# Four u_b places, x in whole blocks, earlier gates and weight blocks loaded in pairs

## The chip, the cores and the metric

The kernel runs on the eight cores of one Trainium2 chip. The time is that of the slowest core, in microseconds of device time, as the median of several runs. One more execution was recorded by the hardware profiler; all rows below are from it.

## What is computed

One inference step of a hybrid decoder layer in float32: a pooling branch (u_a, gate_a), a gated linear recurrence (u_b, gate_b), merge gates (m_a, m_b), one output projection and a LayerNorm. Cut to what matters here:

```
proj = x @ w_in                       # (tokens, 2048) x (2048, 10240)
u_a, gate_a, u_b, gate_b, m_a, m_b = split(proj)
diff = causal means of u_a over 2, 4, 8, 16 rows, minus u_a
y_a  = (diff @ pool_w) * pool_scale * silu(gate_a)
xc   = conv_b + sum over k < 4 of u_b[t - 3 + k] * conv_w[k]
r, i = sigmoid(xc @ lru_wa + lru_ba), sigmoid(xc @ lru_wx + lru_bx)   # 16 blocks of 128
log_a = -8 * r * softplus(-lru_L);  a = exp(log_a)
h    = scan of a * h + sqrt(-expm1(2 * log_a)) * (i * xc)
y_b  = h * silu(gate_b)
merged = sigmoid(m_a + b0) * (y_a @ w_proj_a) + sigmoid(m_b + b1) * (y_b @ w_proj_b)
y    = layernorm(2 ** 0.25 * x + merged @ w_out)
```

There are 512 prompt tokens and 8 samples of 8 new tokens with stored states.

## The kernel before

Every core reads all weights. Cores 0 to 6 have the role LONG: 64 tokens of the prompt each, and the 448 ahead of them, over which the core computes u_b and the recurrence itself, so that no core waits for another. Core 7 has the role SHORT: the first 64 tokens and the 64 sample tokens.

**u_b** goes by 16 tiles n of 128 channels, each in 8 ticks (u_b n.0 to n.7). A tick on LONG is two k tiles of three matmuls (high part of the weight by high and low part of x, low part of the weight by the high part of x; L531 to L533), 48 for a tile. The weights of a tile are two blocks of 512 KB, half a tile each. ScalarE (ACT) makes the high part of a block (L662), VectorE (DVE) the low part (L810), and x is split in the same way at the start. Behind each tile ACT copies u_b out of PSUM (L686), DVE runs the four taps of the convolution (L856, L859), ACT and DVE split the result (L696, L868), PE multiplies it by the gate weights (gates n, six matmuls, L543 to L545), and ACT and DVE go through the recurrence (L703 to L716, L875 to L922) to y_b.

**Rows** are the other products. A row block is 512 KB of weights, 256 of the 2048 inputs by 512 output columns, and four matmul records of the trace on LONG (L588; L583 for u_a). On LONG they come as a batch behind each u_b tile, on SHORT behind each half tile. The last 64 blocks are those of proj_b, which need y_b, and of out.

**The plan.** The class `Plan` writes the order of all steps out: `todo` holds the row units in the order of `FIRST` and `BETWEEN`, a count of rows is dealt to every batch so that `LEFT` remain behind the last u_b tile beside those of `LAST`, and gates n−1 stand behind tick 7 of tile n. `follow` hangs the work of ACT, DVE and POOL behind steps of that list by ticks (`CONV`, `CONV_SPLIT`, `RECUR`).

**The stream.** SP issues all weight loads in one queue, in the order in which PE uses the blocks, 248 blocks with those of x (L480 x, L482 u_b, L484 rows). A load waits until its place is free. There are 20 places on LONG: a ring of `UB_RAW` = 3 for u_b and one of 17 for rows (3 and 15 on SHORT). Twelve tail places lie over the split x and come free when the last u_b tile is over (eight of them when its first half is). Where a load has to wait, the queue behind it waits too.

Of the kernel before, what the change touches and what calls it, by code (L numbers as in the profile page):

```python
# [23 lines left out]
P = 128  # L24
# [22 lines left out]
HIST_PARTS = UB_TICKS  # L47
# [4 lines left out]
UB_RAW, UB_HI, AHEAD = 3, 2, 6  # L52
# [21 lines left out]
           *(("proj_b", p, 0) for p in range(PANELS))]  # L74
LAST = [("proj_b", p, 1) for p in range(PANELS)] + [("out", p, 0) for p in range(PANELS)]

GATES = 7
CONV, CONV_SPLIT = (0, 0, 0, 0), 3
# [16 lines left out]
class Plan:  # L95
# [3 lines left out]
    def __init__(self, r):  # L99
# [3 lines left out]
        self.at, self.due, self.todo, self.tick_end = {}, [], [], []  # L103
        for unit in FIRST + BETWEEN:
            self.unit(unit)
        done = 0
        every = self.r.batch
        ticks, blocks = DT * UB_TICKS - ROWS_FROM, sum(s[0] == "row" for s in self.todo) - LEFT
        for n in range(DT):
            for t in range(UB_TICKS):  # L110
                if t % (UB_TICKS // UB_PARTS) == 0:
                    self.block(("u_b", n, t * UB_PARTS // UB_TICKS))
                if n == 0 and r.older:
                    self.block(("x_hist", t))
# [16 lines left out]
        self.todo.sort(key=lambda x: 0 if x[0] == "mix" or x[2] != "out" else 3 if x[3] >= 2 else 1 if x[4] < OUT_EARLY else 2)  # L131
        for t in range(GATES + 10):
            if t == GATES:
                self.step(("gates", DT - 1))
            for _ in range(TAIL_ROWS.get(t, 0)):
                self.row()
            self.tick_end.append(len(self.steps) - 1)
        while self.todo:
            self.row()
        self.tasks_first = self.tick_end[TASKS_FIRST]  # L140
# [12 lines left out]
    def turn_due(self):  # L153

        while self.due and self.due[0][0] <= 0:
# [42 lines left out]
    def ranks(self):  # L198
# [11 lines left out]
        self.is_split = [b[0] == "u_b" and not self.r.raw_ub or b[0] == "x_hist" or b[0] == "row" and b[1] in self.r.split_kinds for b in self.blocks]  # L210
# [7 lines left out]
        raw, before = self.places(("u_b", "row", "x_hist"), {"u_b": ub, "row": rows, "x_hist": rows})  # L218
# [13 lines left out]
        self.raw, self.raw_before, streamed, self.raw_count = raw, before, {}, {}  # L232
        for j in range(n):
            streamed[raw[j]] = self.raw_count[j] = streamed.get(raw[j], 0) + 1

        begins = {j: i for j, i in first.items()} | {j: self.at["u_b", 0, b[1]] for j, b in enumerate(self.blocks) if b[0] == "x_hist"}
# [21 lines left out]
    def follow(self):  # L258
# [57 lines left out]
LONG = Role("long", SEQ - OWN, HIST + 1, 0, True, False, (), 0, 17, 12, UB_TICKS)  # L316
SHORT = Role("short", 0, 0, 8, False, True, ON_X, 7, 15, 3, UB_TICKS // 2)
# [28 lines left out]
def allocate(nc, ctx, r, raw):  # L346
# [53 lines left out]
    "x_hi x_lo hi_ready dve_lo block_used small_hi small_lo "  # L400
# [34 lines left out]
def own_piece(block):  # L435

    each = HIST_PARTS // OWN_PARTS
    return block[1] // each if block[0] == "x_hist" and block[1] % each == 0 else None
# [13 lines left out]
BIAS_WITH = 6  # L452


def sync_program(sp, nc, r, b, plan, s, io, landed):
# [5 lines left out]
    for j, block in enumerate(plan.blocks):  # L461
# [3 lines left out]
        if own_piece(block) is not None:  # L465
            x_own(own_piece(block))
# [3 lines left out]
        if plan.raw[j] == WARM_SLOT and plan.raw_count[j] == 1:  # L470
            sp.wait_ge(s.warm, 1)
            sp.wait_ge(s.table_loaded, 1)
        before = plan.raw_before[j]
        if before is not None and plan.blocks[before][0] == "x_hist":
            wait_lo(sp, plan, s, before)
        elif before is not None:
            sp.wait_ge(s.block_used, plan.done[before])
        raw = raw_block(b, plan, j)
        if kind == "x_hist":
# [827 lines left out]
```

## Time and profile before

| | us |
|---|---|
| median of 3 runs | 472.82 (472.76 to 473.91) |
| the profiled execution, its own time | 474.74 |
| its span, core 0 (slowest) | 472.9 |
| spans of cores 1 to 6 (LONG) | 470.8, 471.5, 471.5, 469.7, 471.8, 466.8 |
| span of core 7 (SHORT) | 466.1 |
| TensorE busy on core 0 | 429.0 (91%) |
| VectorE, ScalarE, GpSimd busy | 242.5, 183.3, 29.5 |
| moved by core 0 | 138.06 MB, 292 GB/s on the mean |

The span runs from the first to the last instruction of a core. A busy time says little on its own here: the stages of the kernel have different limits, so the chain of waits (which follows the end back to what released it) and the windows (busy time of each engine in a stretch, with the rate of the transfers) have to be read together.

### The profile page before, as it was taken

The page shows a single profiled execution, that of the slowest core. Times are in us where ns is not written, and L with a number is a line of the kernel's source. Part 1 is how long each engine was busy: PE and PEld are TensorE (multiplying, and loading weights), DVE is VectorE, ACT ScalarE, POOL GpSimd, SP SyncE. Part 2 cuts the span into 40 slices and gives each one's busy share as a digit, 9 for nine tenths or more (in the row PEclk, how much of TensorE's full clock was granted, in tenths as well). Part 3 has the DMA queues.
Part 4 walks back from the last instruction along what each step waited for, and adds up shares of the span by engine and source line. Part 5 has one row for each costly group of instructions (what it writes and reads, how often), then busy time and mean ns, then how long its engine had stood idle before and what let it go on. Part 6 is the DMA issues. An engine that isn't in the chain of part 4 may idle for free.

```text
span 472.9 us, 5093 instructions; the slowest of 8 cores (466.1 to 472.9 us)
## 1 busy us (share of the span) xinstructions
PE 429.0 (91%) x1780; PEld 237.7 (50%) x1780; DVE 242.5 (51%) x373; ACT 183.3 (39%) x248; POOL 29.5 (6%) x60
## 2 busy tenths in 40 slices
PE   6879999999999999999999999999999995895650
PEld 2647365384848483746565564748374722231100
DVE  2645164081837446636645765546564568622124
ACT  3630254212653625544636273563446265210000
POOL 0010101001000000010000001010101000010002
PEclk9888999999999999999999999999999999798995
DMA  7999999939698999999989899999999999999942
GB/s 185 322 330 322 325 325 326 315 117 307 223 301 285 286 316 264 328 334 325 328 254 329 274 322 334 293 302 301 347 298 304 336 340 318 304 319 314 316 161 49
DMA packets 41043, 138.06 MB, mean 292 GB/s; under 512 B 4851, under 2 KB 7651, under 8 KB 40690
## 3 DMA queue, kind: packets, MB, share of 16 engines
q1 hardware_dynamic: 37762, 132.66, 87.4%
q10 hardware_dynamic: 2912, 3.32, 2.4%
q0 software_dynamic: 336, 1.67, 1.4%
q8 instruction: 17, 0.28, 0.2%
q14 instruction: 16, 0.13, 0.1%
HBM read 137.01 MB, written 0.62 MB: 291 GB/s over the span
## 4 chain that ended last, share of the span: by engine, by line
PE 76%; DMA 13%; DVE 4%; SPq 2%; ACT 2%; issue 1%; POOL 0%; DVEq 0%; ACTq 0%
PE ps L588 28%; PE ps L531 13%; PE ps L532 12%; PE ps L533 12%; PE ps L583 6%; DMA sb_all_raw<-row_w 5%; DMA sb_long_tail_raw<-row_w 4%; DMA sb_all_raw<-ub_w 4%; PE ps L544 1%; PE ps L543 1%; PE ps L545 1%; SPq L480 1%; DVE sb_long_z L1068 1%; DVE sb_long_z L1067 1%; PE ps L598 1%
## 5 line engine op out<-in xcount | busy, mean ns | idle before, releaser
L531 PE MATMUL ps<-sb_long_x_s,sb_long_hi 128*128 128x512 f32 x256 | 105.6, 412 | 8.4 <-DVE sb_long_x_s L810 5.8
L532 PE MATMUL ps<-sb_long_x_s,sb_long_hi 128*128 128x512 f32 x256 | 102.8, 402 | 0.0
L533 PE MATMUL ps<-sb_long_x_s,sb_long_lo 128*128 128x512 f32 x256 | 102.7, 401 | 0.0
L588 PE MATMUL ps<-sb_all_raw,sb_long_x_own 128*64 128x512 f32 x448 | 100.3, 595 | 0.0
L810 DVE TENSOR_TENSOR sb_long_lo<-sb_all_raw,sb_long_hi 128x1024 fp32r<-128x1024 f32 x32 | 39.1, 1222 | 90.4 <-ACT sb_long_hi L662 90.4
L531 PEld LDWEIGHTS ps<-sb_long_x_s,sb_long_hi 128*128 128x128 f32 x256 | 49.2, 192 | 32.3 <-issue 9.2
L662 ACT ACTIVATE sb_long_hi<-sb_all_raw 128x1024 fp32r<-128x1024 f32 x32 | 33.8, 1057 | 72.9 <-DMA sb_all_raw<-ub_w 72.9
L588 PEld LDWEIGHTS ps<-sb_all_raw,sb_long_x_own 128*64 128x64 f32 x448 | 31.6, 137 | 58.9 <-issue 58.5
L533 PEld LDWEIGHTS ps<-sb_long_x_s,sb_long_lo 128*128 128x128 f32 x256 | 49.1, 192 | 12.0
L532 PEld LDWEIGHTS ps<-sb_long_x_s,sb_long_hi 128*128 128x128 f32 x256 | 49.3, 193 | 11.6 <-issue 0.5
L724 ACT ACTIVATE sb_long_low<-ps 64x512 f32<-64x512 f32 x22 | 13.1, 594 | 79.5 <-PE ps L588 79.4
L859 DVE SCALAR_TENSOR_TENSOR sb_long_conv_x<-sb_long_conv_ext,sb_long_params,sb_long_conv_x 128x512 f32<-128x512 f32 x48 | 36.1, 752 | 1.7
L1075 POOL TENSOR_TENSOR sb_long_small_lo<-sb_long_small_raw,sb_long_small_hi 128x256 fp32r<-128x256 f32 x16 | 17.3, 1079 | 269.8 <-ACT sb_long_small_hi L678 269.8
L974 DVE TENSOR_TENSOR sb_long_val<-ps,sb_long_low 64x512 f32<-64x512 f32 x18 | 12.3, 682 | 35.9 <-ACT sb_long_low L724 35.8
L583 PE MATMUL ps<-sb_all_raw,sb_long_x_own 128*80 128x512 f32 x64 | 27.9, 594 | 0.0
L588 PE MATMUL ps<-sb_all_raw,sb_long_m_s 128*64 128x512 f32 x80 | 20.1, 639 | 6.3 <-DMA sb_all_raw<-row_w 6.2
L696 ACT ACTIVATE sb_long_conv_x_hi<-sb_long_conv_x 128x512 fp32r<-128x512 f32 x16 | 10.1, 631 | 37.2 <-DVE sb_long_conv_x L859 37.2
L678 ACT ACTIVATE sb_long_small_hi<-sb_long_small_raw 128x256 fp32r<-128x256 f32 x16 | 6.6, 411 | 37.4 <-PE ps L545 37.4
L935 DVE SCALAR_TENSOR_TENSOR sb_long_val<-sb_long_z,ps 64x512 f32<-64x512 f32 x4 | 2.7, 679 | 35.1 <-PE ps L588 35.1
L716 ACT ACT_TABLE_LOAD x16 | 20.5, 1283 | 0.3
L915 DVE TENSOR_TENSOR_SCAN sb_long_root<-sb_long_decay,sb_long_gx 128x512 f32<-128x512 f32 x16 | 20.0, 1249 | 0.5
L588 PE MATMUL ps<-sb_all_raw,sb_long_yb_s 128*64 128x512 f32 x88 | 19.5, 594 | 0.0
(107 smaller groups left out, 417.6 us busy)
## 6 DMA issues: line engine op xcount, KB each, us to landing
sb_all_raw<-row_w SPq DMA_DIRECT2D x186, 512.0 KB, 12.2
sb_all_raw<-ub_w SPq DMA_DIRECT2D x32, 512.0 KB, 11.0
sb_long_tail_raw<-row_w SPq DMA_DIRECT2D x22, 512.0 KB, 18.9
sb_all_raw<-long_x_hist SPq DMA_DIRECT2D x8, 432.0 KB, 10.7
sb_long_small_raw<-lru_w ACTq DMA_DIRECT2D x16, 128.0 KB, 7.3
sb_long_bias<-b_merge SPq DMA_DIRECT2D x8, 256.0 KB, 12.7
sb_long_pool_w<-pool_w ACTq DMA_DIRECT2D x1, 1024.0 KB, 11.6
sb_long_x_own<-long_x_own SPq DMA_DIRECT2D x4, 160.0 KB, 9.5
```

Source lines behind the costliest of these rows:

```text
L531: pe.matmul(out, hi, b.x_s[:, k, 0:r.u], start=k == 0, stop=False)
L532: pe.matmul(out, hi, b.x_s[:, k, r.u:], start=False, stop=False)
L533: ins = pe.matmul(out, lo, b.x_s[:, k, 0:r.u], start=False, stop=k == DT - 1)
L583: ins = pe.matmul(bank[0:r.xo], b.x_own[:, k, :], w, start=first and a == 0, stop=last and a == 1)
L588: ins = pe.matmul(out, x, w, start=begin, stop=end)
L662: act.activation(dst, src, ACT.Copy).then_inc(s.hi_ready, 1)
L716: act.activation(b.root[:, :], b.half[:, :], ACT.Sqrt, scale=0.25).then_inc(s.root_ready, 1)
L724: act.activation(b.low[:, :], ps[OWN:P, BANK_ROW[u % 2], :], ACT.Copy).then_inc(s.row_low, 1)
L810: dve.tensor_tensor(dst, src, f32(hi), ALU.subtract).then_inc(s.dve_lo, 1)
L859: ins = dve.scalar_tensor_tensor(out=b.conv_x[:, :], in0=b.conv_ext[:, k:k + X], scalar=col(CONV_W + k * DT), in1=b.conv_x[:, :], op0=ALU. ...
L915: dve.tensor_tensor_scan(b.root[:, :], b.decay[:, :], b.gx[:, :], 0.0, ALU.mult, ALU.add).then_inc(s.h_ready, 1)
L1075: pool.tensor_tensor(b.small_lo[:, :], b.small_raw[:, :], f32(b.small_hi[:, :]), ALU.subtract).then_inc(s.small_lo, 1)
```

## The change

- `UB_RAW` goes from 3 to 4, and the ring of rows from 17 to 16 (SHORT: 15 to 14).
- x comes in 8 whole blocks of 512 KB instead of 8 of 432 KB and 4 of 160 KB. POOL copies the part that the rows read out of the landed blocks, and reports it by `x_kept`. Three small loads move from ACT's queue to SP's.
- The weights lie in memory so that two neighbouring blocks are 8 KB in a row per partition. Two blocks that also have neighbouring places are loaded together (1 MB, one signal for both): 15 u_b tiles and 72 pairs of rows. Such a load is issued when both places are free. The blocks of proj_b and out, and u_b tile 0, still are single loads of 512 KB, now as 4 KB pieces that lie 8 KB apart.
- On LONG, gates n−1 stand behind tick 1 of tile n (gates 0 behind 1.3), and what follows them moves with them. The convolution stands among the rows right behind the tile. The units come in the order `LONG_UNITS`; five more row blocks stand ahead of the end of the last u_b tile (one of them in the first batch). Behind it six rows come ahead of gates 15.
- On SHORT, gates n−1 stand behind the rows of the half tile instead of ahead of them.
- A bias is loaded only to the partitions that read it (128 KB instead of 256 on LONG).

The diff, cut to its core:

```diff
-UB_RAW, UB_HI, AHEAD = 3, 2, 6
+UB_RAW, UB_HI, AHEAD = 4, 2, 6
...
+LONG_UNITS = [("gate_b", 0, 0), ("gate_b", 1, 0), ("u_a", 0, 0), ("u_a", 1, 0), ("gate_a", 0, 0), ("gate_a", 1, 0), ("mix", 0, 0), ("gate_b", 2, 0), ("mix", 1, 0),
...
+IN_PAIRS = ("u_a", "gate_a", "gate_b", "m_a", "m_b", "proj_a")
...
+GATES_AT = {(1, 3): 0} | {(n + 1, 1): n for n in range(1, DT - 1)}
+WITH_N = {"small_hi": -3, "small_load": -1, "copy_ub": 0, "conv": 0.12, "conv_split": 0.36, "gate_tanh": 2, "decay_parts": 2, "gated": 2, "less": 3, "root": 3,
...
+LAST_BURST = 6
+LONG_LEFT = 3
...
+def landed_wait(engine, plan, landed, j):
+
+    j = plan.lead.get(j, j)
+    engine.wait_ge(landed[plan.raw[j]], 16 * plan.raw_count[j])
...
                 self.step(("u_b", n, t))
-                if n and t == GATES:
+                if edges and (n, t) in GATES_AT:
+                    self.step(("gates", GATES_AT[n, t]))
...
+                    for i in range(LAST_BURST if edges and n == DT - 1 else upto - done):
+                        self.row()
...
+                if n and t == GATES and not edges:
                     self.step(("gates", n - 1))
...
+        self.lead, self.twin = {}, {}
+        for j, b in enumerate(self.blocks):
+            if b[0] == "u_b" and b[1] and b[2] == 0:
+                other = self.at["block", "u_b", b[1], 1]
+            elif b[0] == "row" and b[1] in IN_PAIRS and b[3] % 2 == 0:
+                other = self.at["block", "row", b[1], b[2], b[3] + 1]
+            else:
+                continue
+            if raw[other] == raw[j] + 1 and raw[other] < self.r.ring:
+                self.lead[other], self.twin[j] = j, other
...
-LONG = Role("long", SEQ - OWN, HIST + 1, 0, True, False, (), 0, 17, 12, UB_TICKS)
-SHORT = Role("short", 0, 0, 8, False, True, ON_X, 7, 15, 3, UB_TICKS // 2)
+LONG = Role("long", SEQ - OWN, HIST + 1, 0, True, False, (), 0, 16, 12, UB_TICKS)
+SHORT = Role("short", 0, 0, 8, False, True, ON_X, 7, 14, 3, UB_TICKS // 2)
...
+        twin = plan.twin.get(j)
+        for k in (() if j in plan.lead else (j,) if twin is None else (j, twin)):
...
+            before = plan.raw_before[k]
+            if before is not None and plan.blocks[before][0] == "x":
+                wait_lo(sp, plan, s, before)
+                sp.wait_ge(s.x_kept, plan.blocks[before][1] + 1)
+            elif before is not None:
+                sp.wait_ge(s.block_used, plan.done[before])
...
-            sp.dma_start(raw, io["row_w"][row_offset(*which)]).then_inc(landed[plan.raw[j]], 16)
+            of = io["row_w"][row_offset(*which) // 2]
+            half = which[2] % 2 * HALF
+            if twin is not None:
+                sp.dma_start(both, of).then_inc(landed[plan.raw[j]], 16)
+            elif j not in plan.lead:
+                sp.dma_start(raw, of[:, half:half + HALF]).then_inc(landed[plan.raw[j]], 16)
...
-                sp.dma_start(b.bias[:, m % 2, :], io["b_merge"][m].partition_broadcast(P)).then_inc(s.bias_landed, 16)
+                lanes = slice(OWN, P) if r.halves else slice(0, r.tok)
+                sp.dma_start(b.bias[lanes, m % 2, :], io["b_merge"][m].partition_broadcast(lanes.stop - lanes.start)).then_inc(s.bias_landed, 16)
...
+        pool.tensor_copy(b.x_own[:, part * X_K:(part + 1) * X_K, :], x_block(raw_block(b, plan, j))[:, :, r.older:]).then_inc(s.x_kept, 1)
...
-        return w.reshape(k, 2, P, n, PANEL).transpose(3, 0, 2, 1, 4).reshape(n * k, P, HALF)
+        return w.reshape(k // 2, 2, 2, P, n, PANEL).transpose(4, 0, 3, 1, 2, 5).reshape(n * k // 2, P, 2 * HALF)
```

What stands in the queues at three places follows; a row names the line, the operation, the tile written and the one read, and its shape, and xN counts equal instructions in a row.

**SP on LONG, the last loads.** `ub_w` is u_b, `row_w` rows; `sb_all_raw` are the places of the rings, `sb_long_tail_raw` the tail places. Before, from the two loads of u_b 14 on:

```order
L482 DMA sb_all_raw<-ub_w 128x1024 x2
L484 DMA sb_all_raw<-row_w 128x1024 x4
L490 DMA sb_long_bias<-b_merge 128x512
L484 DMA sb_all_raw<-row_w 128x1024 x6
L482 DMA sb_all_raw<-ub_w 128x1024 x2
L484 DMA sb_all_raw<-row_w 128x1024 x17
L484 DMA sb_long_tail_raw<-row_w 128x1024 x12
L484 DMA sb_all_raw<-row_w 128x1024 x20
L484 DMA sb_long_tail_raw<-row_w 128x1024 x10
```

And now, from the batch ahead of the pair of u_b 14 on:

```order
L557 DMA sb_all_raw<-row_w 128x2048 x4
L566 DMA sb_long_bias<-b_merge 64x512
L550 DMA sb_all_raw<-ub_w 128x2048
L559 DMA sb_all_raw<-row_w 128x1024 x10
L550 DMA sb_all_raw<-ub_w 128x2048
L559 DMA sb_all_raw<-row_w 128x1024 x16
L559 DMA sb_long_tail_raw<-row_w 128x1024 x12
L559 DMA sb_all_raw<-row_w 128x1024 x20
L559 DMA sb_long_tail_raw<-row_w 128x1024 x6
```

Each u_b tile is one load, and 16 + 12 + 20 + 6 = 54 row blocks stand behind the last one instead of 17 + 12 + 20 + 10 = 59.

**SP on LONG, the first loads**, from u_b 0's second half on. Before:

```order
L482 DMA sb_all_raw<-ub_w 128x1024
L459 DMA sb_long_x_own<-long_x_own 128x320
L480 DMA sb_all_raw<-long_x_hist 128x864 x2
L459 DMA sb_long_x_own<-long_x_own 128x320
L480 DMA sb_all_raw<-long_x_hist 128x864 x2
L484 DMA sb_all_raw<-row_w 128x1024 x3
L482 DMA sb_all_raw<-ub_w 128x1024 x2
```

Now, from the last of the small loads on:

```order
L547 DMA sb_long_keep<-long_keep 128x8
L543 DMA sb_all_raw<-long_x 128x1024
L552 DMA sb_all_raw<-ub_w 128x1024
L543 DMA sb_all_raw<-long_x 128x1024 x4
L557 DMA sb_all_raw<-row_w 128x2048 x2
L550 DMA sb_all_raw<-ub_w 128x2048
```

Ahead of u_b 1 there are four row blocks in two loads instead of three in three, and u_b 1 comes whole.

**PE on LONG, around gates 1.** Before, from the last matmul of u_b 2 on (L583 is the batch, L633 a transposition):

```order
L533 MATMUL ps<-sb_long_x_s,sb_long_lo 128x512
L543 MATMUL ps<-sb_long_conv_x_hi,sb_long_small_hi 128x512
L544 MATMUL ps<-sb_long_conv_x_lo,sb_long_small_hi 128x512
L545 MATMUL ps<-sb_long_conv_x_hi,sb_long_small_lo 128x512
L543 MATMUL ps<-sb_long_conv_x_hi,sb_long_small_hi 128x512
L544 MATMUL ps<-sb_long_conv_x_lo,sb_long_small_hi 128x512
L545 MATMUL ps<-sb_long_conv_x_hi,sb_long_small_lo 128x512
L633 MATMUL ps<-sb_long_ident,sb_long_gate_tok 128x64 x4
L583 MATMUL ps<-sb_all_raw,sb_long_x_own 80x512 x20
L531 MATMUL ps<-sb_long_x_s,sb_long_hi 128x512
```

Now the same gates 1, with the last two matmuls of u_b 2's tick 1 ahead of them:

```order
L607 MATMUL ps<-sb_long_x_s,sb_long_hi 128x512
L608 MATMUL ps<-sb_long_x_s,sb_long_lo 128x512
L618 MATMUL ps<-sb_long_conv_x_hi,sb_long_small_hi 128x512
L619 MATMUL ps<-sb_long_conv_x_lo,sb_long_small_hi 128x512
L620 MATMUL ps<-sb_long_conv_x_hi,sb_long_small_lo 128x512
L618 MATMUL ps<-sb_long_conv_x_hi,sb_long_small_hi 128x512
L619 MATMUL ps<-sb_long_conv_x_lo,sb_long_small_hi 128x512
L620 MATMUL ps<-sb_long_conv_x_hi,sb_long_small_lo 128x512
L606 MATMUL ps<-sb_long_x_s,sb_long_hi 128x512
L607 MATMUL ps<-sb_long_x_s,sb_long_hi 128x512
```

The gates of a tile have gone from behind the 48 matmuls of the next tile to behind the first 12 of them.

## Rows read from the trace of the kernel before

**Rows 1.** The cores: span and mean granted clock.

```profile
core 0: 472.9 us, clock 0.964
core 7: 466.1 us, clock 0.955
```

**Rows 2.** Chain of waits, core 0: start us, us, what (x: instructions).

```profile
332.39 9.59 PE ps L588 x44
354.77 8.73 PE ps L588 x40
376.31 6.18 PE ps L588 x28
...
407.40 24.91 DMA sb_all_raw<-row_w
...
437.79 18.48 DMA sb_long_tail_raw<-row_w
456.40 1.09 PE ps L588 x4
```

**Rows 3.** Windows, core 0: us, PE, PEld, DVE, ACT, POOL busy, clock, DMA share, GB/s.

```profile
20.00:33.20 13.20, 8.80 (x36) 5.13 (x36) 6.32 (x10) 5.36 (x9) 0.86 (x1) 0.98 1.00 329
310.00:332.00 22.00, 22.00 (x98) 12.96 (x97) 10.81 (x16) 11.49 (x15) 1.32 (x3) 1.00 0.98 302
348.00:352.00 4.00, 4.00 (x19) 3.23 (x18) 1.44 (x3) 0.60 (x2) 0.00 (x0) 1.00 0.83 271
348.20:456.30 108.10, 89.62 (x377) 36.45 (x375) 50.24 (x78) 31.28 (x46) 6.22 (x13) 0.95 0.97 312
376.30:456.30 80.00, 61.52 (x255) 18.57 (x254) 34.75 (x55) 21.34 (x32) 4.28 (x10) 0.94 0.98 315
380.00:390.00 10.00, 9.33 (x44) 2.87 (x40) 6.46 (x11) 7.41 (x10) 0.22 (x1) 1.00 1.03 345
420.00:430.00 10.00, 7.64 (x36) 2.19 (x32) 2.05 (x3) 0.59 (x1) 0.53 (x1) 1.00 1.02 263
```

**Rows 4.** SP, core 0: waits (total us, times, longest), then its timeline.

```profile
SPq L482 <- PE ps L533: 153.2, 15, 15.0
SPq L484 <- PE ps L588: 91.6, 75, 5.3
...
336.38 11.75 SPq L482 DMA_DIRECT2D sb_all_raw<-ub_w  x2
348.18 17.14 SPq L484 DMA_DIRECT2D sb_all_raw<-row_w  x17
```

**Rows 5.** Chain of waits, core 0, the head.

```profile
13.21 17.56 DMA sb_all_raw<-ub_w
...
33.24 0.80 PE ps L531
```

**Rows 6.** Instructions by line, core 0: shapes, count, busy us, mean ns, idle before.

```profile
L859 DVE SCALAR_TENSOR_TENSOR sb_long_conv_x<-sb_long_conv_ext,sb_long_params,sb_long_conv_x 128x512 f32<-128x512 f32 x48 | 36.1, 752 | 1.7
L1075 POOL TENSOR_TENSOR sb_long_small_lo<-sb_long_small_raw,sb_long_small_hi 128x256 fp32r<-128x256 f32 x16 | 17.3, 1079 | 269.8 <-ACT sb_long_small_hi L678 269.8
L868 DVE TENSOR_TENSOR sb_long_conv_x_lo<-sb_long_conv_x,sb_long_conv_x_hi 128x512 fp32r<-128x512 f32 x16 | 11.0, 685 | 0.1
L696 ACT ACTIVATE sb_long_conv_x_hi<-sb_long_conv_x 128x512 fp32r<-128x512 f32 x16 | 10.1, 631 | 37.2 <-DVE sb_long_conv_x L859 37.2
L686 ACT ACTIVATE sb_long_conv_ext<-ps 128x512 f32<-128x512 f32 x16 | 9.5, 592 | 0.3 <-issue 0.3
L856 DVE TENSOR_SCALAR sb_long_conv_x<-sb_long_conv_ext,sb_long_params 128x512 f32<-128x512 f32 x16 | 8.7, 547 | 2.1
```

**Rows 7.** Core 7 (SHORT): a PE wait and window 60 to 345; its last rows.

```profile
PEld ps L543 <- DVE sb_short_conv_x_lo L868: 14.8, 8, 2.9
...
60.00:345.00 285.00, 271.68 (x1364) 216.62 (x1363) 212.17 (x372) 191.67 (x279) 36.76 (x99) 0.99 0.99 324
...
405.41 48.08 PE ps L588 x112
```

More of the change, by code:

```diff
@@ L102, in __init__ @@
         self.mixing, self.mix_in, self.at_edges = None, {}, self.r.halves
[L103 to L104 removed]
+        self.at, self.due, self.todo, self.marks = {}, [], [], []
+        for unit in LONG_UNITS if r.halves else FIRST + BETWEEN:
             self.unit(unit)
         done = 0
[L107 to L108 removed]
+        every, edges = r.batch, self.at_edges
+        ticks, blocks = DT * UB_TICKS - ROWS_FROM, sum(s[0] == "row" for s in self.todo) - (LONG_LEFT if edges else LEFT)
         for n in range(DT):
@@ L151, in step, with mark, reached, pair_last @@
                 self.turn_due()
-    def turn_due(self):
-        while self.due and self.due[0][0] <= 0:
+    def mark(self, tick):
+        self.marks.append((tick, len(self.steps) - 1))
+    def reached(self, tick):
+        return max(i for at, i in self.marks if at <= tick + 1e-6)
+    def pair_last(self):
+        last = [s for s in self.todo if s[0] == "row" and self.units[s[1]][::2] == ("proj_b", 1)]
+        order = sorted(last, key=lambda s: (s[3] // 2, s[4], s[3]))
+        first = self.todo.index(last[0])
+        self.todo[first:first + len(last)] = order
+    def turn_due(self, now=False):
+        while self.due and (now or self.due[0][0] <= 0):
             turn = self.due.pop(0)[1]
@@ L209, in ranks @@
         self.done = {j: k + 1 for k, j in enumerate(order)}
-        self.is_split = [b[0] == "u_b" and not self.r.raw_ub or b[0] == "x_hist" or b[0] == "row" and b[1] in self.r.split_kinds for b in self.blocks]
+        self.is_split = [b[0] == "u_b" and not self.r.raw_ub or b[0] == "x" or b[0] == "row" and b[1] in self.r.split_kinds for b in self.blocks]
         split_rows = [j for j, b in enumerate(self.blocks) if b[0] == "row" and self.is_split[j]]
@@ L217, in ranks @@
         ub, rows = list(range(UB_RAW)), list(range(UB_RAW, self.r.ring))
-        raw, before = self.places(("u_b", "row", "x_hist"), {"u_b": ub, "row": rows, "x_hist": rows})
+        raw, before = self.places(("u_b", "row", "x"), {"u_b": ub, "row": rows, "x": rows})
         *_, half, last_ub = (j for j, b in enumerate(self.blocks) if b[0] == "u_b")
@@ L432, in lo_block, with x_block @@
     return b.lo[:, plan.raw[j], :]
-def own_piece(block):
-    each = HIST_PARTS // OWN_PARTS
-    return block[1] // each if block[0] == "x_hist" and block[1] % each == 0 else None
+def x_block(raw):
+    return raw.rearrange("p (k n) -> p k n", k=X_K)
 def own_tiles(part):
@@ L452 @@
 BIAS_WITH = 6
+HEAD_LOADS = 2
 def sync_program(sp, nc, r, b, plan, s, io, landed):
@@ L469, in sync_program @@
                 x_own(part)
[L470 to L477, printed above, removed]
-        raw = raw_block(b, plan, j)
-        if kind == "x_hist":
-            sp.dma_start(raw[:, 0:DT // HIST_PARTS * r.older], io[r.name + "_x_hist"][which[0]]).then_inc(landed[plan.raw[j]], 16)
+        twin = plan.twin.get(j)
@@ L1122, in pool_program @@
         pool.wait_ge(s.states_landed, 16 * 4)
+    for part in range(X_PARTS if r.older else 0):
+        j = plan.at["block", "x", part]
+        landed_wait(pool, plan, landed, j)
+        pool.tensor_copy(b.x_own[:, part * X_K:(part + 1) * X_K, :], x_block(raw_block(b, plan, j))[:, :, r.older:]).then_inc(s.x_kept, 1)
     conv_hist(0)
```

143 lines of the change are left out of this document (86 added, 57 removed).

## The prediction

> **What bounds the kernel now.** I read the cores first: core 0, one of the seven LONG cores, is the slowest with 472.9 us, and core 7, the SHORT one, needs 466.1 [rows 1]. Then the chain of waits on core 0, from its end backwards [rows 2]. The last thing waited for is a transfer into the tail places, which lands at 437.79 + 18.48 = 456.3; four matmuls and the LayerNorm take the 16.6 us to 472.9. Before it the chain runs over another weight transfer (407.40, 24.91 us). Between 382 and 402 it has steps of the last recurrences on ACT and DVE, and ahead of those TensorE (PE) with hardly a gap. The windows say the same by stage [rows 3]: PE is busy 22.00 of 22 us from 310 to 332, while the stream there runs at 302 GB/s; after 376.3 PE is busy 61.52 of 80 us, and the DMA share is 0.98 at 315 GB/s. So there are two stages: PE sets the pace until the last u_b tile ends (376.3, call it T1), and the weight stream sets the end after it. The end is earlier only if more bytes have landed by T1, or the stream is faster, or T1 itself is earlier and the stream can use that.
>
> Why had so little landed by T1? SP's waits answer: 15 waits, 153.2 us in all, for the last u_b matmul at the ub_w issue [rows 4]. With three u_b places the second half of tile n+1 takes the place of the first half of tile n, so SP stands until the middle of tile n, and every row block behind that load stands in the same queue. The last of these waits holds SP from 336.38 to 348.1, and only then are 17 row blocks issued in a row [rows 4]; the window 348 to 352 shows the stream run dry (share 0.83, 271 GB/s) [rows 3]. The order of SP's instructions shows 17 + 12 + 20 + 10 = 59 blocks behind the last u_b load, all of them issued after 348.
>
> **The change part by part.**
>
> *Four u_b places.* The u_b pair of tile n+1 needs only tile n−1 to be over, which it is when SP gets there. The 15 waits go; what is next is the ring of row places, which then stays full: PE uses about 12.7 blocks per tile of 12.8 + 9.6 = 22.4 us (376.31 − 363.50 for a tile's 48 matmuls and six of gates, 9.59 for a batch of 11) [rows 2], which is 6.66 MB or 297 GB/s, under the 329 GB/s of the head window at share 1.00 [rows 3]. So when the batch behind u_b 14 begins, its 11 blocks have landed, five more of the 54 that the new order has behind the last u_b load (16 places), and the u_b 15 pair; 49 blocks are left. From there nothing holds the stream: the batch frees 11 places, eight of the twelve tail places come free in the middle of u_b 15, the rest at its end.
>
> *Head.* The first half of u_b 1 landed at 30.77, split on ScalarE and VectorE, and PE began at 33.24 [rows 5]. Now four row blocks instead of three stand ahead of it, and it lands with its second half: 1.05 MB more, at 329 GB/s 3.2 us later. The x bytes are the same 4.19 MB, in 8 loads instead of 12. ACT and DVE split 8 tiles of 1024 columns instead of 8 of 864 and 4 of 320, a little less in all. POOL's eight copies of x are bounded from above by its 1079 ns for a 128x256 subtraction [rows 6], 8.6 us, spread over the arrival of eight blocks on an engine that was busy 0.86 of 13.2 us there [rows 3]; the first rows wait for the last copy, but u_b 0 has to end first. I take 0, and 1 us if that cover is gone.
>
> *More rows in the middle.* Five more row blocks come before T1. One of them falls into the head's wait, four cost PE 8.73 / 10 = 0.873 us each [rows 2], 3.5 us. So T1 moves from 376.3 to 376.3 + 3.2 + 3.5 = 383.0. This is no loss while the stream sets the end: PE then has five blocks less behind T1.
>
> *Gates sooner.* The six matmuls of gates n−1 move from behind tile n to behind its second tick: their number is the same. They wait for the conv of tile n−1: copy 592, 547, three of 752, the split 631 and 685 ns [rows 6], 4.7 us in a row and some 7.5 with the sums of the rows between. In front of them stand the batch (8.73 us) and 12 matmuls of 0.237 (12.8 / 54), 11.6 us. So 0 to the path, with 4 us to spare. If the cover went, PE would wait at every tile, and all rows, hence all places and all loads, behind it. At T1 the last gates come after six rows instead of fifteen, so y_b 15 is ready some 8 us sooner; the rows that need it come late in either order.
>
> *Pairs, layout, bias.* 87 loads of 1 MB replace 174; proj_b and out (the 54 blocks after T1 and ten before) stay 512 KB, and are now read as 4 KB pieces 8 KB apart instead of in one run. The trace has neither form. Bounds from the busiest windows: 344 GB/s (345 in 380 to 390) is the best that the present loads reach, 263 (420 to 430) the worst at full share [rows 3]. I take what they average, 312 from 348.2 on. A pair waits for both its places, one block (1.66 us) later at worst. The bias loads carry 1.05 MB less, in the middle, where PE sets the pace: 0.
>
> As for 1 MB loads, the rows show 512 KB loads at share 1.00 with 329 GB/s [rows 3]. The Trainium skill ("DMA: Bandwidth & Descriptors", section "Measured (HBM→SBUF, 128 partitions, SWDGE, issued from GpSimd)") advises at least 1 MiB per transfer to come over 75% of the peak. By that rule the middle would stream faster, where PE is the bound, so the sum would be the same but for the lead.
>
> *The sum on LONG.* The batch behind u_b 14 begins at 383.0 − 22.4 = 360.6. Left then: 49 x 0.524 = 25.7 MB, and x_rows, gamma and beta with 1.6, and 0.2 of small ones, 27.5 MB. At 312 GB/s that is 88.1 us: the last lands at 448.7, against 456.3. PE has 61.5 − 5 x 0.873 = 57.1 us of work behind 383.0, so 440 to 441: the stream still sets the end. With the same 16.6 us the span is **465.3**; with one block less landed, 467.
>
> *SHORT.* Its gates move behind the rows of the half tile instead of ahead of them. PE waited 14.8 us there, eight times mostly [rows 7]. Its stream was at 0.99 of its share from 60 to 345 [rows 7], so part of that wait only becomes a wait for data; with 14 row places and pairs it has less slack too. Its last 48.08 us are PE alone [rows 7]. I take 452 to 466: without any gain it stays at 466.1.
>
> The slowest core then is at 465.3 to 466.1. The profiled execution took 474.74 us with a span of 472.9; the median, 472.82, is the span less 0.1. **Forecast 466.0.**
>
> **The rivals.**
>
> *The lead isn't gained* (the change doesn't do what it says): pairs and 16 places instead of 17 leave as many blocks landed at T1 as now. Then the stream needs behind T1 the 80 us of now less five blocks of 1.66 (0.524 / 0.315): 383.0 + 71.7 + 16.6 = 471.3. For it: 75 waits for row places, 91.6 us, are already there beside the u_b ones [rows 4]. Against it: each of those is short (5.3 at most), and the demand is 10% below what the stream can do.
>
> *A faster tail.* At 344 GB/s 27.5 MB take 80 us, and the last lands at 440.5, as PE gets there: 457 to 458. For it: two windows show that rate. Against it: the tail's loads are the single ones. The Trainium skill ("DMA: Bandwidth & Descriptors", section "iDMA fabric — 4 AXI ports for 8 engines, asymmetric across TPBs") has about 702 GB/s for two cores with 1 MiB loads in 4 KiB rows; an estimate from that, 351 each, would give 78.3 us and the same end.
>
> *A slower tail*, the one on the other side: the 54 single blocks are no longer contiguous, and every load's 128 pieces stand at a power of two apart. If the rate falls to that of the worst window, 263 GB/s, 27.5 MB take 104.6 us: 360.6 + 104.6 + 16.6 = 481.8. It decides from 284 GB/s down (96.8 us, 474.0). For it: all bytes that set the end are of this form, on all cores. Against it: a piece is still 4 KB in a row, as a partition's piece is today. The Trainium skill ("DMA: Bandwidth & Descriptors", section "Latency and other measured facts") reports that row pitches at large powers of two cost rate, 207 GB/s at 512 KiB; no run here shows it at 8 KB.
>
> *Gates that wait.* If the conv chain is late by d at each of 14 tiles, T1 and the end move by 14 d; from d = 0.6 us the gain is gone (474). It has 4 us to spare, so this is unlikely.
>
> **How the numbers follow.** Forecast 0.62, lead not gained 0.13, faster tail 0.08, slower tail 0.12, waiting gates or a late SHORT core 0.05. About 0.3% (1.4 us) is what a measurement of this kernel can tell from no change: 471.4 to 474.2. The first and third case, and a part of the second (0.04), are faster: 0.74. The rest of the second and a little of the last two make 0.10 for the same, and 0.16 are slower. The range goes from the faster tail, 458, to the lead not gained with a stream of 302 GB/s (71.7 x 315 / 302 = 74.8 us, 474.4), 474.
>
> **What would show it.** Right: no wait at the u_b issue but the ring's; the chain of core 0 still ends in a tail transfer, landing near 449; PE full from 40 to 383; the last u_b tile ending near 383; a first u_b 1 matmul near 36.4; the tail at 305 to 325 GB/s. Wrong: the tail's rate under 290 or over 335, idle time of PE before the moved gates, a stream that still runs dry ahead of the last tile, or core 7 as the slowest.

## The result, and the profile after

The changed kernel takes 492.21 us (491.12 to 493.03, 4 runs) against 472.86: a ratio of 1.0396, 95% interval 1.0371 to 1.0421. It is slower, where 466.0 and faster was forecast. Two things went the way of the rivals or of no step at all, and each is larger than the whole expected gain.

The cores of the changed kernel, answering to [rows 1]:

```profile
core 0: 491.1 us, clock 0.944
...
core 7: 448.6 us, clock 0.963
```

SHORT (core 7) got 17.5 us faster. All LONG cores got slower, by 11.5 us (core 6) to 21.5 us (core 4). I follow core 0, as the prediction did. Its chain of waits (start us, us, what), first the end, answering to [rows 2]:

```profile
394.29 1.89 PE ps L665 x8
...
428.62 24.97 DMA sb_all_raw<-row_w
453.72 1.02 PE ps L665 x3
454.74 18.93 DMA sb_long_tail_raw<-row_w
```

The shape is that of before: the last u_b tile, then the weight stream, which ends in a tail transfer. But the last u_b tile ends at 394.3 instead of the forecast 383.0, and the last transfer lands at 454.74 + 18.93 = 473.7 instead of 448.7. So 11.3 us are lost ahead of the last tile and 79.4 − 65.7 = 13.7 behind it. Windows of core 0 (us; PE, PEld, DVE, ACT, POOL busy; clock, DMA share, GB/s), answering to [rows 3]:

```profile
60.00:80.00 20.00, 10.73 (x43) 8.32 (x42) 11.73 (x18) 8.71 (x12) 0.90 (x3) 0.74 1.00 335
...
310.00:332.00 22.00, 22.00 (x100) 13.02 (x98) 14.02 (x20) 10.04 (x13) 1.83 (x3) 1.00 1.01 314
350.50:372.90 22.40, 22.40 (x102) 13.16 (x100) 12.40 (x17) 10.77 (x14) 1.82 (x3) 1.00 1.01 304
372.90:394.30 21.40, 20.90 (x94) 12.50 (x92) 16.06 (x21) 10.14 (x15) 2.77 (x4) 1.00 1.00 289
394.30:473.70 79.40, 60.87 (x234) 18.18 (x234) 28.11 (x45) 14.57 (x23) 3.37 (x8) 0.87 0.92 285
```

Two rows are out of line. From 60 to 80 PE is busy 10.7 of 20 us, where it had to be full. And once the single loads of proj_b and out are in the stream (from about 350), the rate falls to 304, 289 and 285 GB/s, though the DMA engines are busy: 1.00 of their share at 289, where 0.98 gave 315 before.

**The hole at 60 to 71**, in the chain of core 0:

```profile
27.90 29.41 DMA sb_all_raw<-ub_w
57.33 1.07 ACT sb_long_hi L737
58.42 1.23 DVE sb_long_lo L883
59.65 1.15 DVE sb_long_decay L953
...
64.15 0.53 DVE sb_long_conv_x L929
...
66.25 0.59 DVE sb_long_val L1047
...
70.14 0.70 DVE sb_long_gate_tok L1059
70.97 0.66 PE ps L710 x4
...
72.35 0.43 PE ps L607
```

and PE's own rows (in brackets the idle time before one, and who ended it):

```profile
51.29 8.80 PE L665 MATMUL ps<-sb_all_raw,sb_long_x_own 128*64 128x512 f32 x40
...
70.97 0.66 PE L710 MATMUL ps<-sb_long_ident,sb_long_gate_tok 64*128 64x64 f32 x4 [9.27 <-DVE sb_long_gate_tok L1059]
```

The pair of u_b 2 lands at 57.3. Its split stands in the queues of ACT and DVE ahead of the recurrence of tile 0, the convolution of tile 1 and the gate_b 0 sum, so the convolution, the sum and the rest of that recurrence start after 59. PE, whose batch was over at 60.1, got through the first tick of u_b 2 and then waits 9.3 us for the last of them, the sum, which it transposes (L710). Gates 1, one tick further on, would have waited too, as DVE makes the low part of their input only at 68.2. Two rows of DVE:

```profile
68.19 0.69 DVE L941 TENSOR_TENSOR sb_long_conv_x_lo<-sb_long_conv_x,sb_long_conv_x_hi 128x512 fp32r<-128x512 f32 x1 [0.70 <-ACT sb_long_conv_x_hi L771]
...
71.08 1.23 DVE L883 TENSOR_TENSOR sb_long_lo<-sb_all_raw,sb_long_hi 128x1024 fp32r<-128x1024 f32 x1 [0.26 <-ACT sb_long_hi L737]
```

The first matmuls after the wait take 0.43 us, about twice the 0.24 of those elsewhere: the clock is at its lower level (1.2 GHz) there, and 0.74 on the mean of the window.

In the kernel before, ACT and DVE stood in the same place at no cost. Their rows and PE's:

```profile
55.42 1.06 ACT L662 ACTIVATE sb_long_hi<-sb_all_raw 128x1024 fp32r<-128x1024 f32 x1 [16.58 <-DMA sb_all_raw<-ub_w]
...
56.51 1.23 DVE L810 TENSOR_TENSOR sb_long_lo<-sb_all_raw,sb_long_hi 128x1024 fp32r<-128x1024 f32 x1 [14.44 <-ACT sb_long_hi L662]
...
48.84 4.51 PE L588 MATMUL ps<-sb_all_raw,sb_long_x_own 128*64 128x512 f32 x20
53.28 10.53 PE L583 MATMUL ps<-sb_all_raw,sb_long_x_own 128*80 128x512 f32 x24
...
76.33 0.46 PE L633 MATMUL ps<-sb_long_ident,sb_long_gate_tok 64*128 64x64 f32 x4
```

DVE waited 14.4 us for u_b 2 there too. But five gate_b blocks and six of u_a kept PE busy for 15.0 us, until 63.8. The new order of units has ten gate_b blocks in that batch, 8.8 us. The data come 1.9 us later (57.33 against 55.42); what is gone is the cover. A second part of the change adds to it: the transposition of the sum stood behind all of u_b 2 and gates 1 (L633, at 76.3), and now stands behind the first tick of u_b 2, ahead of gates 1. An estimate of its share from these rows, with the queues as they stand: had both stayed behind the tile, PE would have stopped where the tile's second half begins, at about 65.7 (60.1 + 24 x 0.235), and waited for the split that ends at 72.3 (71.08 + 1.23), some 6.6 us instead of 9.3. No run tests the earlier place alone.

SP's waits on core 0 (total us, times, longest), answering to [rows 4]:

```profile
SPq L539 <- PE ps L665: 221.9, 50, 25.7
SPq L559 <- PE ps L665: 65.8, 38, 11.2
...
SPq L539 <- PE ps L608: 4.7, 1, 4.7
```

For a u_b matmul (L608) the pairs waited once, 4.7 us, instead of 15 times and 153.2 us. The waits are now for places of rows (L539 stands ahead of pairs, L559 ahead of single loads).

### The profile page after: what moved, and what is told of

Its sections match the earlier page's. It is cut to its first block, busy times and chain, and to the rows that moved or that the text cites. A ratio compares the mean times of both kernels' runs of the same rounds, so it can differ in the third digit from the quotient of the medians.

```text
span 491.1 us, 5087 instructions; the slowest of 8 cores (448.6 to 491.2 us)
## 1 busy us (share of the span) xinstructions
PE 436.1 (89%) x1780; PEld 239.5 (49%) x1780; DVE 249.9 (51%) x369; ACT 183.4 (37%) x244; POOL 40.0 (8%) x68
## 4 chain that ended last, share of the span: by engine, by line
PE 65%; DMA 21%; DVE 7%; ACT 2%; issue 2%; SPq 1%; DVEq 0%; ACTq 0%
PE ps L665 23%; PE ps L606 11%; PE ps L607 10%; PE ps L608 10%; DMA sb_all_raw<-ub_w 10%; PE ps L660 6%; DMA sb_all_raw<-row_w 5%; DMA sb_long_tail_raw<-row_w 4%; DMA sb_all_raw<-long_x 3%; PE ps L618 1%; PE ps L620 1%; PE ps L619 1%; DVE sb_long_conv_x L932 1%; DVE sb_long_val L1047 1%; PE ps L710 1%
## 5 line engine op out<-in xcount | busy, mean ns | idle before, releaser
L608 PE MATMUL ps<-sb_long_x_s,sb_long_lo 128*128 128x512 f32 x256 | 102.9, 402 | 0.0
L608 PEld LDWEIGHTS ps<-sb_long_x_s,sb_long_lo 128*128 128x128 f32 x256 | 49.1, 192 | 12.0
L1148 POOL TENSOR_TENSOR sb_long_small_lo<-sb_long_small_raw,sb_long_small_hi 128x256 fp32r<-128x256 f32 x16 | 20.0, 1248 | 312.2 <-ACT sb_long_small_hi L753 312.2
L948 DVE SCALAR_TENSOR_TENSOR sb_long_gx<-sb_long_i_tanh,sb_long_conv_x 128x512 f32<-128x512 f32 x16 | 11.1, 693 | 59.4 <-ACT sb_long_i_tanh L779 59.4
L778 ACT ACTIVATE sb_long_r_tanh<-ps,sb_long_bias_ri 128x512 f32<-128x512 f32 x16 | 11.0, 691 | 76.5 <-PE ps L620 71.9
L665 PE MATMUL ps<-sb_all_raw,sb_long_m_s 128*64 128x512 f32 x80 | 22.5, 698 | 9.8 <-DMA sb_all_raw<-row_w 9.8
L665 PE MATMUL ps<-sb_all_raw,sb_long_yb_s 128*64 128x512 f32 x104 | 24.8, 625 | 4.3 <-DVE sb_long_val L1047 3.8
L988 DVE TENSOR_TENSOR_SCAN sb_long_root<-sb_long_decay,sb_long_gx 128x512 f32<-128x512 f32 x16 | 24.3, 1518 | 0.1
L761 ACT ACTIVATE sb_long_conv_ext<-ps 128x512 f32<-128x512 f32 x16 | 9.6, 598 | 37.0 <-POOL sb_long_small_lo L1148 16.3
## 6 DMA issues: line engine op xcount, KB each, us to landing
sb_all_raw<-long_x SPq DMA_DIRECT2D x8, 512.0 KB, 10.7
```

The lines of the kernel that those rows point to most:

```text
L608: ins = pe.matmul(out, lo, b.x_s[:, k, 0:r.u], start=False, stop=k == DT - 1)
L665: ins = pe.matmul(out, x, w, start=begin, stop=end)
L948: dve.scalar_tensor_tensor(out=b.gx[:, :], in0=b.i_tanh[:, :], scalar=1.0, in1=b.conv_x[:, :], op0=ALU.add, op1=ALU.mult).then_inc(s.gated, 1)
L988: dve.tensor_tensor_scan(b.root[:, :], b.decay[:, :], b.gx[:, :], 0.0, ALU.mult, ALU.add).then_inc(s.h_ready, 1)
L1148: pool.tensor_tensor(b.small_lo[:, :], b.small_raw[:, :], f32(b.small_hi[:, :]), ALU.subtract).then_inc(s.small_lo, 1)
```

## The experiments

My theories: the tail is slow because its 4 KB pieces lie 8 KB apart (pitch); the tiles are late because the split of u_b 2 stands in the queues of ACT and DVE with too few rows on PE to cover it (queue and cover); the lead of the four places is real. All kernels were timed beside the kernel before on the same chip; ratios are to that.

**1. The tail flat again.** proj_b and out lie in memory as one run of 512 KB per block; all else is the changed kernel.

```diff
...
-                sp.dma_start(raw, of[:, half:half + HALF]).then_inc(landed[plan.raw[j]], 16)
+                one = io["flat_w"][row_offset(*which) - row_offset("proj_b", 0, 0)] if of is None else of[:, half:half + HALF]
+                sp.dma_start(raw, one).then_inc(landed[plan.raw[j]], 16)
...
```

> The changed kernel with one thing undone: the 64 blocks of proj_b and out lie in memory as 512 KB in one run again. Pitch theory (4 KB pieces 8 KB apart stream slower): the rate from 354 to 440 us goes from 291-299 GB/s at full share back to 312-325, and the time from 492 to 482-485. Rival (the form of these loads does not matter, the tail is slow because all LONG cores stream at full share at once, and because the tiles end 19 us later): the rate stays under 300 and the time at 490-493. Either way the idle 9 us of TensorE near 61-71 us stay.

483.78 us, ratio 1.0189 (1.0160 to 1.0218): two points of the four come back. The tail on core 0:

```profile
395.90:465.50 69.60, 56.61 (x234) 16.55 (x234) 28.05 (x45) 14.54 (x23) 3.35 (x8) 0.95 0.96 312
```

The rate is the forecast's 312, and the tail takes 69.6 us instead of 79.4.

**2. The same in the kernel before.** Only the layout of proj_b and out becomes that of the change, in loads of 512 KB as ever.

```diff
-            sp.dma_start(raw, io["row_w"][row_offset(*which)]).then_inc(landed[plan.raw[j]], 16)
+            if which[0] in ("proj_b", "out"):
+                half = which[2] % 2 * HALF
+                one = io["pitch_w"][(row_offset(*which) - row_offset("proj_b", 0, 0)) // 2][:, half:half + HALF]
+            else:
+                one = io["row_w"][row_offset(*which)]
+            sp.dma_start(raw, one).then_inc(landed[plan.raw[j]], 16)
...
```

> The kernel before with one thing of the change: proj_b and out lie in memory in pairs of blocks and are still loaded one by one, so as 4 KB pieces 8 KB apart. Pitch theory: the rate in the 80 us behind the last u_b tile falls from 315 to about 290 GB/s and the time rises from 472.9 to 478-482. Rival (the form does not matter): 472-474.

483.13 us, ratio 1.0163 (1.0122 to 1.0204). The slowest core (1) behind its last u_b tile, in the kernel before and here:

```profile
372.70:454.10 81.40, 63.88 (x260) 19.55 (x258) 34.75 (x55) 21.35 (x32) 4.25 (x10) 0.92 0.96 313
```

```profile
374.50:464.50 90.00, 68.73 (x261) 19.73 (x259) 34.75 (x55) 21.32 (x32) 4.26 (x10) 0.87 0.92 287
```

The layout alone does it, and costs 8.6 us on that core. The LONG cores of this execution run at 287 to 309 GB/s behind their last u_b tile, against 308 to 315 in the kernel before, so it doesn't hit all cores alike; the time is that of the worst.

**3. The split of u_b 2 later**, behind the batch's last row but one instead of the middle of u_b 1:

```diff
+        if self.r.halves:
+            made[self.at["block", "u_b", 2, 0]] = self.at["u_b", 2, 0] - 1
```

> The changed kernel with one entry of the plan moved: the split of the first half of u_b 2 stands in the queues of ACT and DVE behind the last row but one of the batch ahead of it, instead of behind the middle of u_b 1. Queue theory (DVE stands from 51 to 59 us for the landing of the u_b 2 pair, and the recurrence, the convolution and the gate_b sum that TensorE needs stand behind it): the idle 9.3 us near 61-71 fall under 2, the clock stays at 1.0 there, the last u_b tile ends near 383 instead of 394, and the time falls by 8 to 11 us to 481-484. Rival (TensorE is short of data there anyway, since the pair lands at 58): the idle time only moves, and the time falls by less than 3 us.

489.68 us (488.74 to 490.66), beside 475.58 for the kernel before on that chip: 3.0% slower instead of 4.0%, with no interval on record. ACT and PE of core 0 after the batch:

```profile
63.38 1.99 ACT L739 ACTIVATE sb_long_hi<-sb_all_raw 128x1024 fp32r<-128x1024 f32 x2
```

```profile
65.74 0.80 PE L608 MATMUL ps<-sb_long_x_s,sb_long_hi 128*128 128x512 f32 x1 [5.26 <-DVE sb_long_lo L885]
```

The wait falls from 9.3 to 5.3 us and is now for u_b 2 itself, and the expected 8 to 11 us didn't come (experiment 4 shows 4.2 on one chip). It isn't the transfer that is late: ACT begins the split at 63.4, some 6 us after the pair landed in the changed kernel, since it now stands behind the convolution and the gate_b sum. Whichever of the two stands first, the split or the work for the sum, the other is late as long as PE has only 8.8 us of rows.

**4. Both edits**, 1 and 3.

> Both edits together. If the tail's layout and the queue behind the late pair are two separate causes: 471-475 us, the sum of both gains. If the weight stream alone sets the end: about what the flat tail alone gives, 482-485.

479.6 us, ratio 1.0098 (1.0069 to 1.0127), slower than the 471 to 475 expected of two causes. On the same chip edit 3 takes 4.2 us off the flat tail's 483.78. As edit 3 brought less than I had priced, so did the sum; the two gains do add.

**5. And the cover back**: with edits 1 and 3, u_a 0 stands ahead of gate_b 1.

```diff
-LONG_UNITS = [("gate_b", 0, 0), ("gate_b", 1, 0), ("u_a", 0, 0), ("u_a", 1, 0), ("gate_a", 0, 0), ("gate_a", 1, 0), ("mix", 0, 0), ("gate_b", 2, 0), ("mix", 1, 0),
+LONG_UNITS = [("gate_b", 0, 0), ("u_a", 0, 0), ("gate_b", 1, 0), ("u_a", 1, 0), ("gate_a", 0, 0), ("gate_a", 1, 0), ("mix", 0, 0), ("gate_b", 2, 0), ("mix", 1, 0),
```

> The changed kernel with the flat tail (proj_b and out as 512 KB in one run), the late split of u_b 2, and u_a 0 put ahead of gate_b 1 in the order of the units, so that the batch ahead of u_b 2 takes TensorE about 14 us as before instead of 8.8. If the rest of the lateness of the last u_b tile (391 against the forecast 383) is TensorE waiting for the u_b 2 pair (5.3 us and a lower clock after it): no wait there, the last u_b tile ends at 383-386 on core 0, 21-22 MB are left for the stream, and the time is 470-473. Rival (the tiles are late for another reason, the gates or the pairs): the last u_b tile still ends at 389-392, time 477-480.

470.1 us, ratio 0.9939 (0.9911 to 0.9966), 0.6% faster than the kernel before. Windows of core 0, and its last landing in the chain:

```profile
60.00:80.00 20.00, 20.00 (x75) 12.79 (x74) 8.55 (x14) 10.39 (x13) 0.00 (x0) 1.00 1.00 342
...
383.10:451.00 67.90, 54.59 (x234) 16.21 (x234) 28.07 (x45) 14.55 (x23) 3.35 (x8) 0.97 0.97 315
...
433.40 17.59 DMA sb_long_tail_raw<-flat_w
```

PE is full, the last u_b tile ends at 383.1, the tail runs at 315 GB/s and its last byte lands at 451.0, with a span of 467.6. The forecast's numbers for these were 383.0, 312, 448.7 and 465.3.

**6. The cover without the late split**: edits 1 and 5's order.

> The changed kernel with the flat tail and u_a 0 ahead of gate_b 1, but with the split of u_b 2 where the change has it. If the order of the rows is what uncovered the wait (TensorE has 13.9 us of rows ahead of u_b 2 instead of 8.8): TensorE waits 3-5 us near 66-71 for the gate_b sum, and the time is 472-476. If the place of the split alone decides: the wait stays near 9 us and the time near 480.

476.04 us, ratio 1.0061 (1.0039 to 1.0083). PE of core 0:

```profile
69.74 0.66 PE L712 MATMUL ps<-sb_long_ident,sb_long_gate_tok 64*128 64x64 f32 x4 [3.17 <-DVE sb_long_gate_tok L1061]
```

The order of rows and the queue are two halves of one cause: the order alone leaves 3.2 us of waiting, the later split alone 5.3, both together none.

**7. The layout against a repaired head**: edits 3 and 5's order, the tail as the change has it.

> The changed kernel with the late split of u_b 2 and u_a 0 ahead of gate_b 1, and with the tail as the change has it (4 KB pieces 8 KB apart). If the three causes add up: the last u_b tile ends at 382-384, the stream behind it runs at 285-292 GB/s, and the time is 7 to 9 us above the kernel with the flat tail, 476-479. If the tail's form costs only beside late tiles: within 3 us of it, 470-473.

479.8 us, ratio 1.0142 (1.0106 to 1.0177): two points above experiment 5, the same as between the changed kernel and experiment 1, and a little over the 476 to 479 expected. Core 0 behind its last u_b tile:

```profile
383.20:459.60 76.40, 58.23 (x234) 16.98 (x234) 28.08 (x45) 14.58 (x23) 3.37 (x8) 0.93 0.93 290
```

**8. and 9. What about the layout?** As 7, but the memory of proj_b and out is padded, so that the 4 KB pieces lie 12 KB (1024 numbers more per partition, below) or 8.5 KB (128 more) apart. They still aren't in one run.

```diff
...
+        "pitch_w": np.pad(np.concatenate([panels(of_kind[k]) for k in ("proj_b", "out")]), ((0, 0), (0, 0), (0, 1024))),
```

> The same, but the rows of proj_b and out are padded by 4 KB, so that the 4 KB pieces lie 12 KB apart. If the distance of 8 KB, a power of two, is what slows them: back to 308-318 GB/s and 469-472. If it is that they are not in one run: 285-292 GB/s and 476-479 as without the padding.

> The same with a padding of 512 B, so 8.5 KB apart. Power of two theory: 308-318 GB/s and 469-472, if a small padding is enough. One run theory: 285-292 GB/s and 476-479.

12 KB: 469.82 us, ratio 0.9929 (0.9906 to 0.9951), as fast as the flat tail. 8.5 KB: 473.86 us, 1.0021 (0.9997 to 1.0045). Core 0 with 12 KB, and core 5 with 8.5 KB, one of the slower:

```profile
381.60:447.90 66.30, 54.93 (x234) 16.45 (x234) 28.09 (x45) 14.55 (x23) 3.35 (x8) 0.95 0.98 316
```

```profile
382.50:452.90 70.40, 56.73 (x234) 16.90 (x234) 28.09 (x45) 14.58 (x23) 3.35 (x8) 0.93 0.96 302
```

So it isn't that the pieces aren't in one run; the distance of 8 KB is what costs. 4 KB more take all of the loss away. 512 B more take away more than half of it, which neither theory had priced.

**10. Four places alone**, in the kernel before.

```diff
-UB_RAW, UB_HI, AHEAD = 3, 2, 6
+UB_RAW, UB_HI, AHEAD = 4, 2, 6
```

with 16 and 14 row places instead of 17 and 15.

> The kernel before with one part of the change alone: four u_b places and a ring of 16 (14) places for rows, all else as before, loads one by one. Lead theory (the waits at the u_b issue are why so little had landed by the end of the last u_b tile): these waits fall from 153 us to under 20, the bytes behind the last u_b tile from 25.6 to about 23 MB, the time to 465-469. Rival (the waits only cover a stream that would wait for row places instead): 472-475.

469.59 us, ratio 0.9938 (0.9902 to 0.9975). SP's waits on core 0, and the window behind its last u_b tile:

```profile
SPq L484 <- PE ps L588: 211.5, 110, 15.0
...
SPq L482 <- PE ps L588: 6.2, 12, 1.3
SPq L482 <- PE ps L533: 5.8, 1, 5.8
```

```profile
370.30:448.10 77.80, 62.92 (x261) 19.82 (x259) 34.75 (x55) 21.34 (x32) 4.27 (x10) 0.91 0.97 311
```

The bytes behind the last u_b tile fall from 81.4 us x 315 = 25.6 MB (core 0 before, 374.9 to 456.3) to 77.8 x 311 = 24.2. That is 1.4 MB, about half of what was expected: the waits for u_b fall from 153.2 us to 12.0, but those for row places rise from 91.6 to 211.5, which is the mechanism of the first rival.

This one part gives as much as the whole repaired change (0.9938 here, 0.9939 in experiment 5, on one chip). Experiment 5 has 2.8 MB less behind its last u_b tile, but that tile ends at 383.1 on core 0 instead of 370.3 (1.4 us of this are gates 14, which now stand inside it), and the last byte lands at 451.0 instead of 448.1. So the other parts together bring the LONG cores nothing that can be told. Part of the difference is the head: PE begins u_b 1 at 31.5 here and at 36.2 in experiment 5, and from 33 to 42 the granted clock is 1.00 here and 0.63 there. What the head takes and the five moved rows give wasn't taken apart.

**11. No pairs**: as 5, but every load is 512 KB in one run.

```diff
-            if raw[other] == raw[j] + 1 and raw[other] < self.r.ring:
-                self.lead[other], self.twin[j] = j, other
+            pass
...
```

> As the kernel with flat tail, late split and moved u_a, but no load is paired: all blocks are 512 KB in one run and come one by one. If pairs help the stream (core 7 moved 337 GB/s at full share with them against 324 before): core 7 falls back to 324-328 GB/s from 60 to 345 us, and the LONG cores stay within 2 us, as TensorE sets their pace there. Rival (pairs cost, since both places must be free and both halves must land): u_b 1 starts 1 to 3 us sooner and the time falls by 3 us or more.

469.23 us, ratio 0.9911 (0.9878 to 0.9944); the interval overlaps with that of experiment 5. Core 7 from 60 to 345, in experiment 5 and here:

```profile
60.00:345.00 285.00, 277.84 (x1399) 218.63 (x1398) 215.38 (x385) 191.82 (x283) 54.58 (x101) 0.99 0.97 332
```

```profile
60.00:345.00 285.00, 278.05 (x1385) 219.20 (x1385) 212.02 (x381) 189.54 (x278) 53.62 (x101) 0.98 0.97 330
```

The pairs bring the stream nothing that can be told.

**12. Pairs in the tail too**, with edits 3 and 5's order; `pair_last` is left out, so the order of the last proj_b blocks differs as well.

```diff
-IN_PAIRS = ("u_a", "gate_a", "gate_b", "m_a", "m_b", "proj_a")
+IN_PAIRS = ("u_a", "gate_a", "gate_b", "m_a", "m_b", "proj_a", "proj_b", "out")
...
```

> As the kernel with late split and moved u_a, but proj_b and out are loaded in pairs too (1 MB, 8 KB in a row per partition), so that no load reads 4 KB pieces 8 KB apart but u_b 0. If the pitch alone slows the single loads: the tail runs at 312 GB/s or a little more and the time is within 2 us of the flat tail's. If 8 KB in a row is faster than 4 KB at full share: 320-325 GB/s in the tail and 2 to 4 us less than the flat tail. Rival (blocks of a place that comes free in pairs hold the tail up): 3 us or more slower than the flat tail.

472.13 us, ratio 0.9978 (0.9954 to 1.0003). As a pair's partition is 8 KB in a row, the tail is at full rate again:

```profile
382.60:448.10 65.50, 53.20 (x230) 17.41 (x230) 28.01 (x45) 14.55 (x23) 3.35 (x8) 0.95 0.97 329
```

In the profile core 0 gains by it (a span of 465.6 us against 467.6 in experiment 5) and core 1 loses (470.1 against 466.6); on the mean of all ten runs cores 0 to 5 take 467.7 us against 466.1, and the time is 2 us above experiment 5's. Why is open.

## Why the prediction was wrong

- **What bounds the kernel**: held, but for the hole. Up to the last u_b tile PE sets the pace, behind it the stream, on core 0 of every kernel here.
- **The term that failed first: the rate of the tail** (*Pairs, layout, bias*). The forecast put the unseen form of load at the mean of the seen ones, 312 GB/s. It measured 285 on core 0; on its own the layout costs 1.6 to 2.1 points (experiments 1, 2, and 7 against 5), more than the whole forecast gain. The rival *A slower tail* named mechanism and place and had 0.12; its price (263 GB/s) was too steep, its argument against (4 KB in a row either way) was the wrong one, since not the piece but the distance counts. The rival had weighed the 207 GB/s that the Trainium skill states for a pitch of 512 KiB ("DMA: Bandwidth & Descriptors", "Latency and other measured facts"). That is hardly a loss by the same row, which calls 214 the full rate. The row also states that 4 KiB of padding gave the full rate back at a pitch of 4 MiB: at 8 KB experiment 8 agrees, 316 GB/s against 290.
- **The step that was missing: *More rows in the middle*, and its T1 = 376.3 + 3.2 + 3.5.** The new order of units was counted in blocks, all at 0.873 us, and not by what the batch ahead of u_b 2 has to cover. There u_a, at 1.75 us a block (10.53 / 6), gave way to gate_b. PE waited 9.3 us, most of the 11.3 by which T1 missed, and came back at the lower clock; T1 was 394.3. Experiment 5 puts it at 383.1 by moving u_a and one split, so on core 0 the other terms of that sum held.
- ***Head*** held: u_b 1 was forecast for 36.4 and PE began it at 36.34. The step looked only at this first tile, and not at the next pair in the same queue.
- ***Four u_b places***: the waits went as forecast, the lead was over-sized. Behind T1 were 79.4 x 285 = 22.6 MB, not 20.5. In experiment 5, without the slow tail, 67.9 x 315 = 21.4. Before, 80.0 x 315 = 25.2 MB stood behind T1 [rows 3]: of the forecast fall of 4.7 MB 3.8 came, 2.6 of them from the five rows that moved, so the lead itself is 1.2, about half of the 2.1 forecast.
- ***Gates sooner*** held but for u_b 2 (and 0.26 us at gates 0). Its 4 us to spare took the queues of ACT and DVE to be free behind the tile. There they stood for the pair of u_b 2 until 57.3, and the low part that gates 1 need came at 68.9 (68.19 + 0.69), 17.6 us behind the batch's start at 51.3 and not 7.5; the gates were due at 62.9, and the transposition now ahead of them at 61.5. That is the mechanism of *Gates that wait*, at one tile instead of 14, and idle time ahead of the moved gates was one of the signs of being wrong. Later PE is full, as from 310 to 332. At the end PE waits for gates 15 and the sums around them, which costs nothing while the stream sets the end.
- ***SHORT*** was forecast at 452 to 466 and came to 448.6. With the gates in the old place it is at 467.3 (experiment 10), with the gates moved but without pairs at 452.5 (experiment 11): what differs between the two on SHORT is the move, with the loads and splits of the gate weights set later to match. So the move gained, and the caution about 14 places was not needed. It doesn't show in the time, which the LONG cores set.
- **The sum**: 11.3 at T1, 6.7 for 2.1 MB more behind it, 6.9 for the lower rate on 22.6 MB, and 0.8 after the last landing make the 25.8 us between 465.3 and 491.1. The median lies 1.1 us above this span, where the forecast took 0.1 below. With both causes removed, experiment 5's span is 2.3 us above the forecast's 465.3.

## What to carry to other kernels

A load whose form the trace does not have deserves a short run of its own before it goes into the stage that the stream bounds; rows of another form are no bound for it. Two weight blocks that are interleaved so that they can be loaded together should also be loaded together, or have padded rows: 4 KB pieces at a distance of 8 KB cost 8% of the rate on core 0 (290 against 316 GB/s). Here blocks in one run were as good as pairs. Time each part of a change alone as well: here the four places gave all of the gain that the repaired change has. When an order changes, price each batch by the wait that it has been covering. A queue that waits for a transfer costs nothing only as long as the engine behind it has work, and the row to look at is the idle time that cost nothing before.

## What the runs showed of the hardware that was not expected

- Rates behind the last u_b tile of cores 0 to 5: 4 KB pieces 8 KB apart 285 to 301 GB/s (the changed kernel and experiment 7, at DMA shares of 0.91 to 0.96), 12 KB apart 312 to 327, 8.5 KB apart 300 to 317, in one run 309 to 318 (experiment 5). Core 6 is faster throughout: 312 and 304 at 8 KB, 332 at 12 KB, 322 at 8.5 KB, 323 in one run.
- 8 KB in a row per partition was no faster than 4 KB in one run of 512 KB: 332 against 330 GB/s on core 7, whose stream is nearly always full (share 0.97). Behind the last u_b tile pairs ran at 318 to 332 GB/s on the LONG cores (experiment 12) and blocks in one run at 309 to 323 (experiment 5), without a gain in time.
- After 9.3 us without work TensorE's matmuls took 0.43 us, at the lower level of its clock, until 74.3, and then came back to 0.24. The kernel before shows the same level in the head: behind 2.65 us of waiting for u_b 1 its matmuls took 0.43 us until 39.4, and the granted clock is 0.64 from 33 to 42.
